# The first layer norm moved into the even mixer's projection block

### What is the reference?

```python
def layer_norm(x, g, b):
    mu = jnp.mean(x, axis=-1, keepdims=True)
    var = jnp.mean(jnp.square(x - mu), axis=-1, keepdims=True)
    return (x - mu) * lax.rsqrt(var + LN_EPS) * g + b

def modulate(h, mod, idx):
    return h * (1 + mod[:, 3 * idx + 1][:, None]) + mod[:, 3 * idx][:, None]

lat = layer_norm(ALPHA * lat + MACARON * gate * swiglu(...), ln_g[0, 0], ln_b[0, 0])   # 512 tokens
cx = layer_norm(ALPHA * cx + MACARON * gate * swiglu(...), ln_g[0, 0], ln_b[0, 0])     # 256 tokens
h_lat, h_ctx = modulate(lat, m_lat, 1), modulate(cx, m_ctx, 1)
cq, ckv, kr, zb = jnp.split(h_lat @ w_in, [384, 640, 672], axis=-1)    # w_in: 1024 x 1696
ckv_c, kr_c = jnp.split(h_ctx @ w_in[:, 384:672], [256], axis=-1)
...                                                                    # attention, gating
lat = layer_norm(ALPHA * lat + gate * mixer(h_lat, h_ctx), ln_g[0, 1], ln_b[0, 1])
```

### What does the change do?

The first norm's block is gone. `InputNorm` runs its steps inside the projection's block: the first weights are split ahead of the centring and the second chunk's while ScalarE takes the root; gain, shift and modulation are folded into one scale and one shift column per tile (`dve_columns`). VectorE writes the scaled tile, ScalarE adds the shift for the high part, VectorE subtracts for the low part, for all eight tiles of latent columns first and then for those of context columns. The squares of the first four tiles' context columns are added up on VectorE (`dve_square_sum`) rather than taken one by one through TensorE. `pair_product` runs the first two output tiles side by side, and the fourth output tile is the first that reads context columns. After the last split POOL turns `X` into the scaled residual, with gain, shift and `ALPHA` (`pool_keep`); the multiplication at the start of `trunk` is gone.

```diff
@@ -2059,9 +2047,6 @@
 
         @block.gpsimd
         def _(pool):
-            for kk in range(KD):
-                ins = pool.tensor_scalar(k.X[:, kk, 0:S], k.X[:, kk, 0:S], ALPHA, 0.0, ALU.mult, ALU.add)
-            ins.then_inc(out.s_scaled, 1)
             to_one.pool(pool)
             to_two.pool(pool)
             for edge in (conv.Y[:, :, 0:PAD], conv.Y[:, :, PAD + S:]):
@@ -2147,7 +2132,6 @@
                 out.dve_x(dve, kk)
             out.dve_lo(dve, 1)
             out.dve_lo(dve, 2)
-            dve.wait_ge(out.s_scaled, 1)
             for x in range(2):
                 for u in range(2):
                     to_one.dve_add(dve, u, x)
...
-def norm_stage(k, name, X, T, tiles, width, eps, gain, shift=None, center=True, out=None, func=None, then=None, summed=False, keep_rstd=False):
...
+class InputNorm:
...
+    def __init__(self, k, st, segments, z, squares, idx):
+        sb = lambda n, shape: st.enter_context(k.nc.sbuf_tensor(f"n00_{n}", shape, F32))
+        self.k, self.segments, self.z, self.idx = k, segments, z, idx
+        self.sq, self.ssq, self.R = *squares, sb("rstd", [P, T0])
+        self.A, self.B = sb("scale", [P, 2, KD]), sb("shift", [P, 2, KD])
+        self.AG, self.AB = sb("alpha_gain", [P, KD]), sb("alpha_shift", [P, KD])
...
+
+    BY_DVE = 4
+
+    def steps(self):
+        return [(*segment, kk) for segment in self.segments for kk in range(KD)]
+
+    def pe(self, pe):
+        halves = ((0, S), (S, C))
+        for at, n in halves:
+            ins = pe.matmul(self.mu[:, at:at + n], self.k.ones[:], self.k.x_sum[:, at:at + n], start=True, stop=True)
+        ins.then_inc(self.s_mean, 1)
+        for kk in range(KD):
+            pe.wait_ge(self.s_sq, kk + 1)
+            ins = pe.matmul(self.var[:, 0:S], self.k.ones[:], self.sq[:, kk % 2, 0:S], start=kk == 0, stop=kk == KD - 1)
+            if kk >= self.BY_DVE:
+                ins = pe.matmul(self.var[:, S:T0], self.k.ones[:], self.sq[:, kk % 2, S:T0], start=kk == self.BY_DVE, stop=kk == KD - 1)
+            ins.then_inc(self.s_var, 1)
+            if kk == self.BY_DVE:
+                pe.wait_ge(self.s_acc, self.BY_DVE - 1)
+                pe.matmul(self.var[:, S:T0], self.k.ones[:], self.ssq, start=False, stop=False)
+
+    def act(self, act):
+        for kk in range(KD):
+            act.wait_ge(self.s_cen, kk + 1)
+            if kk >= 2:
+                act.wait_ge(self.s_var, kk - 1)
+                act.wait_ge(self.s_acc, min(max(1, kk - 2), self.BY_DVE - 1))
+            act.activation(self.sq[:, kk % 2, :], self.k.X[:, kk, :], ACT.Square).then_inc(self.s_sq, 1)
+        act.wait_ge(self.s_rs, 1)
+        act.activation(self.R[:], self.R[:], ACT.Ln).then_inc(self.s_root, 1)
+        act.wait_ge(self.s_root, 1)
+        act.activation(self.R[:], self.R[:], ACT.Exp, scale=-0.5).then_inc(self.s_root, 1)
+
+    def act_hi(self, act, x_hi, done):
+        act.wait_ge(self.s_cols, 1)
+        for i, (which, at, n, kk) in enumerate(self.steps()):
+            act.wait_ge(self.s_z, i + 1)
+            act.activation(x_hi[:, kk, at:at + n], self.z[:, kk % 2, at:at + n], ACT.Identity, bias=self.B[:, which, kk:kk + 1]).then_inc(done, 1)
+
+    def dve_columns(self, dve):
+        n = [0]
+        link = lambda ins: chained(dve, self.s_chain, n, ins)
+        gain, shift = (self.k.col[:, COLUMN[x]:COLUMN[x] + KD] for x in ("ln_g", "ln_b"))
+        j = 24 * self.idx
+        for which, _, _ in self.segments:
+            of = lambda at: self.k.mod[0][:, which, at:at + KD]
+            dve.tensor_tensor(self.A[:, which, :], gain, of(j + 8), ALU.mult)
+            link(dve.tensor_tensor(self.B[:, which, :], shift, of(j + 8), ALU.mult))
+            dve.tensor_tensor(self.B[:, which, :], self.B[:, which, :], of(j), ALU.add)
+        dve.tensor_scalar(self.AG[:], gain, ALPHA, None, ALU.mult)
+        link(dve.tensor_scalar(self.AB[:], shift, ALPHA, None, ALU.mult))
+        dve.sem_inc(self.s_cols, 1)
+
+    def dve_centre(self, dve):
+        dve.wait_ge(self.s_mean, 1)
+        for kk in range(KD):
+            dve.scalar_tensor_tensor(self.k.X[:, kk, :], self.mu, -1.0 / D, self.k.X[:, kk, :], ALU.mult, ALU.add).then_inc(self.s_cen, 1)
+            if 2 <= kk <= self.BY_DVE:
+                self.dve_square_sum(dve, kk - 1)
+        dve.wait_ge(self.s_var, KD)
+        dve.tensor_scalar(self.R[:], self.var, 1.0 / D, LN_EPS, ALU.mult, ALU.add).then_inc(self.s_rs, 1)
+
+    def dve_square_sum(self, dve, kk):
+        dve.wait_ge(self.s_sq, kk + 1)
+        if kk > 1:
+            dve.wait_ge(self.s_acc, kk - 1)
+        of = lambda m: self.sq[:, m % 2, S:T0]
+        dve.tensor_tensor(self.ssq, of(0) if kk == 1 else self.ssq, of(kk), ALU.add).then_inc(self.s_acc, 1)
+
+    def dve_scale(self, dve, i):
+        which, at, n, kk = self.steps()[i]
+        dve.scalar_tensor_tensor(self.z[:, kk % 2, at:at + n], self.k.X[:, kk, at:at + n], self.A[:, which, kk:kk + 1],
+                                 self.R[:, at:at + n], ALU.mult, ALU.mult).then_inc(self.s_z, 1)
+
+    def dve_lo(self, dve, x_hi, x_lo, s):
+        dve.wait_ge(self.s_root, 2)
+        self.dve_scale(dve, 0)
+        for i, (which, at, n, kk) in enumerate(self.steps()):
+            if i + 1 < len(self.steps()):
+                if i >= 1:
+                    dve.wait_ge(s.x_lo, i)
+                self.dve_scale(dve, i + 1)
+            dve.wait_ge(s.x_hi, i + 1)
+            dve.scalar_tensor_tensor(x_lo[:, kk, at:at + n], self.z[:, kk % 2, at:at + n], self.B[:, which, kk:kk + 1],
+                                     x_hi[:, kk, at:at + n].bitcast(F32), ALU.add, ALU.subtract).then_inc(s.x_lo, 1)
+
+    def pool_keep(self, pool, s):
+        pool.wait_ge(self.s_cols, 1)
+        pool.wait_ge(s.x_lo, len(self.steps()))
+        for kk in range(KD):
+            x = self.k.X[:, kk, 0:S]
+            pool.tensor_tensor(x, x, self.R[:, 0:S], ALU.mult).then_inc(self.s_rescaled, 1)
+            pool.wait_ge(self.s_rescaled, kk + 1)
+            pool.tensor_scalar(x, x, self.AG[:, kk:kk + 1], self.AB[:, kk:kk + 1], ALU.mult, ALU.add)
+
+
@@ -2307,6 +2327,31 @@
     def halves(self, width):
         return [(0, min(width, 512))] + ([(512, width - 512)] if width > 512 else [])
 
+    def pair_product(self, chunk):
+
+        x_hi, x_lo, _ = self.rhs[0]
+        kt = self.rows[chunk]
+        hi, lo = (wide(w[:, chunk % 2, :], 256, kt) for w in (self.w_hi, self.w_lo))
+
+        def rows(pe, bank, m, kk):
+            at = slice(m * P, (m + 1) * P)
+            return split_product(pe, bank, hi[:, kk, at], lo[:, kk, at], x_hi[:, kk, :], x_lo[:, kk, :], self.halves(S), kk == 0, kk == kt - 1)
+
+        def first(pe, bank, s):
+            other = s.bank(s.now + 1)
+            s.bank_free(pe, s.now + 1)
+            for kk in range(kt):
+                self.wait_chunk(pe, s, chunk, kk)
+                pe.wait_ge(s.x_lo, kk + 1)
+                ins = rows(pe, bank, 0, kk)
+                if kk + 1 < kt:
+                    rows(pe, other, 1, kk)
+            return ins
+
+        def second(pe, bank, s):
+            return rows(pe, bank, 1, kt - 1)
+        return first, second
+
     def narrow_product(self, chunk, col=0, width=S):
 
 
@@ -2378,6 +2423,8 @@
                 self.wait_chunk(pe, s, chunk, kk)
                 if first and source == 0 and self.loads:
                     pe.wait_ge(s.x_loads[kk // 2], 32)
+                elif first and self.norm:
+                    pe.wait_ge(s.x_lo, kt + kk + 1)
                 elif first and (source or not self.ready):
                     pe.wait_ge(s.x_lo, at + kk + 1)
                 ins = split_product(pe, bank, hi[:, kk, m * P:(m + 1) * P], lo[:, kk, m * P:(m + 1) * P],
...
@@ -2428,34 +2476,18 @@
                 dve.tensor_tensor(parts.w_lo[:, n % 2, at], raw[:, at], parts.w_hi[:, n % 2, at].bitcast(F32), ALU.subtract).then_inc(s.w_lo, 1)
 
         def tiles_hi(act):
+            if norm:
+                norm.act_hi(act, parts.rhs[0][0], s.x_hi)
+                return
             for n, (x, hi, _) in enumerate(parts.tiles):
-                if parts.modulated:
-                    mod, idx, segments, _ = parts.modulated
-                    j = 24 * idx + n
-                    for which, at, width in segments:
-                        ins = act.activation(hi[:, at:at + width], x[:, at:at + width], ACT.Identity,
-                                             scale=mod[:, which, j + 8:j + 9], bias=mod[:, which, j:j + 1])
-                    ins.then_inc(s.x_hi, 1)
-                    continue
                 act.activation(hi, x, ACT.Copy).then_inc(s.x_hi, 1)
 
-        def tiles_modulated(gp):
-            mod, idx, segments, tmp = parts.modulated
-            for n, (x, _, _) in enumerate(parts.tiles):
-                if n >= 2:
-                    gp.wait_ge(s.x_lo, n - 1)
-                j = 24 * idx + n
-                for which, at, width in segments:
```

(92 more changed lines are left out.)

### What did one profiled run look like?

How to read it: one execution, slowest core, us unless ns; L and a number is a source line. 1 busy time by engine, 2 the same in 40 slices (tenths; PEclk the granted TensorE clock), 3 DMA queues, 4 the chain that set the end, 5 groups by cost and what they waited for, 6 DMA issues and landing times. The chain is left out here.

```text
span 3745.7 us, 44651 instructions
## 1 busy us (share of the span) xinstructions
PE 3500.1 (93%) x17462; PEld 2871.8 (77%) x17462; DVE 2187.1 (58%) x2906; ACT 1517.6 (41%) x1704; POOL 443.1 (12%) x329
## 2 busy tenths in 40 slices
PE   7999999798899999999999999888998998999996
PEld 5888888565888888888758888867876866888885
DVE  6535446338654467557897333552226337999996
ACT  4111111537422233223445222534545235777774
POOL 2000000100110011001111100100000012333441
PEclk9999999899999999999999999999999998999998
DMA  6323323110244335444212322231222326999996
GB/s 240 123 92 102 112 88 100 59 62 1 68 146 135 110 115 180 148 156 147 68 34 68 101 90 90 62 128 46 90 84 74 100 76 248 357 353 352 364 367 240
DMA packets 315223, 522.34 MB, mean 139 GB/s; under 512 B 18500, under 2 KB 274545, under 8 KB 289200
## 3 DMA queue, kind: packets, MB, share of 16 engines
q1 hardware_dynamic: 304016, 507.06, 39.5%
q0 software_dynamic: 11040, 12.91, 1.0%
HBM read 519.91 MB, written 25.17 MB: 146 GB/s over the span
## 5 line engine op out<-in xcount | busy, mean ns | idle before, releaser
L548 PE MATMUL banks<-operand_hi,trunk_weights_hi 128*128 128x512 f32 (+1 forms) x1568 | 569.6, 363 | 32.7 <-DVE operand_lo L1105 10.9
L548 PE MATMUL banks<-operand_lo,trunk_weights_hi 128*128 128x512 f32 (+1 forms) x1568 | 560.5, 357 | 0.0
L548 PE MATMUL banks<-operand_hi,trunk_weights_lo 128*128 128x512 f32 (+1 forms) x1568 | 560.4, 357 | 0.0
L548 PEld LDWEIGHTS banks<-operand_hi,trunk_weights_hi 128*128 128x128 f32 x1568 | 301.4, 192 | 80.4 <-issue 30.8
L548 PEld LDWEIGHTS banks<-operand_lo,trunk_weights_hi 128*128 128x128 f32 x1568 | 301.7, 192 | 41.3 <-issue 0.5
L548 PEld LDWEIGHTS banks<-operand_hi,trunk_weights_lo 128*128 128x128 f32 x1568 | 301.2, 192 | 41.6
L4128 DVE TENSOR_TENSOR ex_w_lo<-weight_ring,ex_w_hi 128x2048 fp32r<-128x2048 f32 x128 | 288.9, 2290 | 41.5 <-ACT ex_w_hi L4063 41.5
L1332 DVE TENSOR_TENSOR trunk_weights_lo<-weight_ring,trunk_weights_hi 128x2048 fp32r<-128x2048 f32 x90 | 206.4, 2293 | 177.2 <-ACT trunk_weights_hi L1287 177.2
L1287 ACT ACTIVATE trunk_weights_hi<-weight_ring 128x2048 fp32r<-128x2048 f32 x90 | 171.7, 1908 | 216.4 <-PE banks L548 216.3
L4063 ACT ACTIVATE ex_w_hi<-weight_ring 128x2048 fp32r<-128x2048 f32 x128 | 241.8, 1913 | 22.1 <-PE banks L3978 22.1
L548 PE MATMUL banks<-trunk_hidden_hi,trunk_weights_hi 128*128 128x512 f32 (+1 forms) x672 | 233.2, 347 | 4.6 <-DVE X L1834 2.1
(11 more groups left out here) (588 smaller groups left out, 7383.4 us busy)
## 6 DMA issues: line engine op xcount, KB each, us to landing
weight_ring<-ffn_w SPq DMA_DIRECT2D x120, 1024.0 KB, 5.2
weight_ring<-w_mod SPq DMA_DIRECT2D x72, 1024.0 KB, 5.1
weight_ring<-w_gate SPq DMA_DIRECT2D x64, 1024.0 KB, 6.2
weight_ring<-w_up SPq DMA_DIRECT2D x64, 1024.0 KB, 7.3
room<-w_down SPq DMA_DIRECT2D x64, 1024.0 KB, 7.2
weight_ring<-w_in SPq DMA_DIRECT2D x26, 1024.0 KB, 5.2
weight_ring<-ffn_w SPq DMA_DIRECT2D x16, 768.0 KB, 4.7
weight_ring<-o_w_pw SPq DMA_DIRECT2D x8, 1024.0 KB, 6.1
```

The costliest lines, as they stand in the source:

```text
L548: ins = pe.matmul(bank[:, at:at + width], w, x[:, at:at + width], start=start and n == 0, stop=stop and n == len(passes) - 1)
```

### How long did it take before?

| | |
|---|---|
| median of three runs | 3750.06 us (3748.81 to 3753.39) |
| profiled execution: own time, span | 3747.85 us, 3745.7 us |
| mean granted TensorE clock | 0.97 |
| busy: TensorE, VectorE, ScalarE, POOL | 93%, 58%, 41%, 12% |
| even mixer's projection, first product starts | 686.14 us after the span's start |

### Faster or slower?

The kernel needs nearly the same time, 0.47% less.

The changed kernel takes 3733.62 us, the median of six runs (3730.41 to 3739.8), against 3749.27 us before (3748.61 to 3753.39): 15.7 us less, a ratio of 0.9953 with a 95% interval of 0.9943 to 0.9963. The profiled execution took 3733.24 us, its span is 3731.5 us, 14.2 us less than the span before.

A forecast was written before the change was run, and what follows sets the result against it. The prediction took TensorE to bound the projection but stand idle at its start. Both output tiles end 708.5 - 688.5 = 20 us earlier, no later stage gives that back: 3750 - 20 = 3730 us, range 3722 to 3739.

The forecast's parts named there:

- The statistics end about where they do now: Before the projection: the weight split moved ahead costs some 2 us, adding context columns on VectorE saves about as much.
- Scaling, gain pass, boundary and weight split are gone: Ahead of the projection's first product, from 672.8 on: these steps, 12 us, disappear.
- Two instructions a tile, 0.72 us each, the eighth tile at 685: VectorE's feed of latent tiles to the projection: 672.8 + 17 x 0.7, the eighth ready at about 685.
- Six matmuls a tile, no gaps, soon the high clock, both tiles done near 688.5: TensorE in the first two output tiles: 0.43 us spacing at first, 2.6 us per tile, finishing 20 us earlier than 708.5.
- Context tiles near 693, when the fourth output tile wants them: Projection's context columns: ready near 693, about when the fourth output tile needs them.
- POOL's rescaling has tens of microseconds of slack: POOL's rescaling, beginning only after the last split: expected to have tens of microseconds to spare.
- a way to no gain: Projection: low clock through four output tiles and TensorE waiting on POOL-slowed weight splits, about 3752 us; slower given 0.03.

The follow-up runs named there:

- second series: The changed kernel, unaltered, run again on the follow-up runs' chip: 3731.02 us, ratio 0.9943 to the kernel before, 21.9 us less than its 15 runs there.

### Why was the prediction right, and where it was off?

The main cause of the measured gain: between the end of the first feed-forward stage and the fourth output tile of the projection the kernel takes 55.3 us instead of 74.4, 19.1 us less (55.1 and 74.5 in a second pair of profiles). Of that, 10.4 us is the way to the first product, since passes over the tiles, a block boundary and a weight split no longer stand ahead of it. The other 8.7 us are the first two output tiles, 13.8 us instead of 22.5: fed without gaps, TensorE saves 3.1 us of idling there, and its clock rises 6 us after the first product and not 18. Behind them nothing changes (17.46 us in both). The forecast was 3730 us, 20 us gained; measured were 3733.6 us, 15.7 us gained, within the range of 3722 to 3739, and 3731.0 us, 21.9 us gained, in a second series.

- "The statistics end about where they do now": from the end of the feed-forward stage to the end of the root it was 21.1 us and is 21.5. The centring starts 1.6 us later, behind the weight split, and takes 1.2 us less from there to the end of the root, so the two nearly cancel; that it is the addition of the context columns on VectorE that saves the 1.2 us was not tested alone.
- "Scaling, gain pass, boundary and weight split are gone": from the end of the root to the first product it was 13.3 us and is 2.5, and TensorE's idle time ahead of that product fell from 17.4 to 6.6 us. With the pair and the order of columns put into the kernel before, but the norm left in its own block, the first product came no earlier and the stretch took 65.0 us; the fused norm is the other 9.7 us.
- "Two instructions a tile, 0.72 us each, the eighth tile at 685": a tile came every 1.45 us, and the eighth at 687.3, which is 685.4 when the 1.9 us by which this profile starts the stretch later are taken off.
- "Six matmuls a tile, no gaps, soon the high clock, both tiles done near 688.5": there were no gaps, but matmuls stayed 0.43 us apart for 6.1 us and the tiles were done at 691.6, in the times of the profile before 689.7. This step was 1.2 us short: the low clock lasted longer than the sum allowed for. How long it lasts differs between executions: the two tiles took 13.8 us in both profiles of the changed kernel, but 12.4 us in a run with the same code up to there, whose clock rose after 2.7 us.
- What brings the high clock early, two tiles side by side as that step implies or the faster feed: either. The second tile was not needed for the rise: with one tile at a time the clock rose 5.8 us after the first product, and the stretch was 2.0 to 2.3 us longer, not the 6 that one theory of that run expected. Nor was the faster feed needed where the pair was there: with context columns between the latent ones, a tile every 2.4 us, the clock rose after 3.5 us, but TensorE then waited for each tile and the stretch was 4.1 to 4.3 us longer. Only one tile at a time at the old pace, every 2.0 us, had kept the clock low for 18 us. The pair and the order of columns, put into the kernel before without the fused norm, gave latent tiles every 1.27 us, a rise after 4.4 us and the two tiles in 13.1 us; so these 8.7 us do not need the fused norm. Whether the pair or the order alone is enough there was not run.
- "Context tiles near 693, when the fourth output tile wants them": in the times of the profile before they were done at 692.5, and the fourth tile began 2.5 us after that.
- "POOL's rescaling has tens of microseconds of slack": it ran from 694.6 to 715.6 and stretched a weight split of VectorE from 1.49 to 2.33 us, but TensorE was never kept waiting, and the stretch behind, to the attention's end, took 218.8 us in both profiles.
- What the sum left out: POOL's multiplication at the start of the trunk, which the change removes. It slowed VectorE's small column operations and splits, on which TensorE waits. With it the trunk's start, from the attention's last part to the first tile added, took 19.4 to 20.3 us in four profiles, without it 17.5 to 18.4 in four; with the multiplication put back alone, 20.2. That is 2.0 us between the means. TensorE's first product there came 6.5 to 7.1 us after the attention's last part with it and 5.3 without, 1.3 to 1.8 us, and that much is the multiplication's; the remainder goes mostly with when the clock rose afterwards, which differed by 2.1 us between the two profiles of the changed kernel as well.

So the parts that the change touches gained between 20 and 21 us, and the second series shows about that much. The two series need not contradict each other: by their 95% intervals the gain is 13.9 to 21.4 us in the first and 16.1 to 26.3 in the second. Why the first shows only 15.7 us is not settled run by run. Its profile lost 1.9 us ahead of the change and 5.8 us behind the trunk's start. Both amounts were other ones in the second profile of the same kernel (2.6 us less ahead of the change, 5.7 us less behind), so they are not a fixed cost of the change. A kernel with the old norm, with only the pair and the order of columns put in, also took 4.8 us more behind the trunk's start than the kernel before. But in five of the six series of kernels that differ from the one before the total gained 1 to 6 us less than the changed stretch and the trunk's start of its profile, in the sixth 1 us more. So a loss of some 3 us on average in stages whose code is the same is not ruled out, and its cause would be open. Where the first series' runs without a profile lost their time, no trace shows.

The forecast named a way to no gain: TensorE at its low clock through all four output tiles, and POOL's rescaling slowing VectorE until TensorE waits. It did not open: the clock rose within the first two tiles, 6.1 us after the first product, and POOL slowed VectorE without TensorE waiting for it.

The Trainium skill, in TensorE: Matmul & The Clock Gate, Part 1, says of the clock's rise: "it's run-variable", the same kernel measuring 6, 11 or 14 slow matmuls at its start. This case agrees, in the middle of a kernel: 14, 13 and 6 distances between matmuls were some 0.43 us or more in three profiles whose code is the same up to there.

### What carries over to other kernels?

Where TensorE waits for operands, add up the passes that each tile goes through between the last statistic and the first matmul (here they held the first product back by 10.4 us), and fold gain, shift and modulation into one scale and one shift; then hand over first the columns that the first tiles need. Where the feed alone brings the high clock, a second output tile beside the first is worth only what the feed leaves idle after the rise, here 2 us of 19. Read a change of half a per cent by stretch in two profiles of each kernel, since stages with the same code differed by 3 to 7 us.

### What did the runs show of the hardware that was not expected?

TensorE's granted clock did not follow busy time alone. Fed a tile (1.28 us of matmuls) every 2.0 us on average, with 0.4 to 0.9 us of idling ahead of every second one, it stayed at 0.5 (1.2 GHz) for 18.2 and 18.6 us in the two profiles of the kernel before; it rose 4.0 and 4.4 us after the last of these idle times, when matmuls followed each other without gaps. Fed every 1.45 us, with no idling that the profile shows in the first 5.8 us, it rose to 1.0 (2.4 GHz); after the rise, pauses of 0.7 to 0.8 us before each tile did not lower it. And in the attention, after 3.15 us of idling, it was 0.50 over ten microseconds that the profile shows as busy throughout (10.00 of 10.00 us), in one execution. In another with the same code and the same idling it was 0.66 over the first five of these and 1.00 over the next five, with TensorE busy 4.5 and 4.1 us of each.

A POOL instruction running beside it slows VectorE's subtraction of two SBUF tensors: 1024 columns took 1.62 us beside POOL's multiplication and 1.22 us without. The Trainium skill, in SBUF — State Buffer, Who interferes with whom, says that a VectorE instruction with two SBUF inputs contends with a GpSimd instruction that reads SBUF. The trace agrees, with 0.4 us for one such instruction.
